# Four changes of instruction order in a two-layer attention and state-space kernel

### What does this kernel compute?

```python
def ssm_mixer(h, hc, w_in, conv_w, conv_b, dt_bias, a_log, d_skip, norm_w, w_out, need_ctx):
    def prep(u):
        z, xbc, dt = split_cols(u @ w_in, SSM_SPLITS)
        xbc = silu(dwconv_centered(xbc, conv_w, conv_b))        # three taps along the tokens
        xs, Bm, Cm = split_cols(xbc, [D_INNER, GROUPS * N, GROUPS * N])
        dt = softplus(dt + dt_bias)
        return z, xs, Bm, Cm, dt
    ...
    # per chunk of 128 tokens, forward and backward, the context chunks first
    y_diag = (C @ B.T * exp(segment sums)) @ x
    y_off  = (C @ state) * exp(acum)
    state  = exp(acum[-1]) * state + B.T @ (w_end * x)
    ...
    y = y_f + y_b + d_skip * xs
    return gated_rms_norm(y, z, norm_w) @ w_out                 # norm within each group

x = x + gt * rms_norm(y, norm_post)
```

### Which lines change?

Four things move; no operation is added or taken away.

- On PE, `y_diag(0)` of a group goes from behind the state product of step 4 to the end of step 3: ahead of that product, and in the last group also ahead of `out1_fill(0)`.
- On ACT, in chunk 1 of a group that has a successor, `conv_lat(G, 1)` and the weight copy `ssm_hi(2 * g + 3, 0, 0)` go from ahead of `y_out` and `squares` to between `squares` and `y_norm`.
- On ACT, from `k = FILL1` (4) on, the load issued behind `y1_hi(k)` is that of `k + 2` instead of `k + 1`; that of 5 goes out before the last `y_out` of the last group. (`y1_load(k + 2)` waits for `y1_lo(k)` of DVE, which frees the buffer.)
- On DVE, `h1_ctx_split(0)` goes ahead of the last `out_added` of layer 0, which before preceded it.

```diff
--- before.py
+++ after.py
@@ -1014,8 +1014,10 @@
 
             act.wait_ge(s_y_loaded[k % 2], 16 * (HEADS // 2 + k // 2 + 1))
             A_.activation(Y1hi[:, k, :], Y1raw[:, k % 2, :], ACT.Copy).then_inc(s_y_hi, 1)
-            if 1 <= k < HEADS - 1:
+            if 1 <= k < FILL1:
                 y1_load(k + 1)
+            elif FILL1 <= k < HEADS - 2:
+                y1_load(k + 2)
 
         def tokens_out(g, i):
             act.wait_ge(s_tokens_transposed, 3 * g + i + 1)
@@ -1084,9 +1086,6 @@
                     cb_hi(g, c + 1)
                 if c < LT - 2:
                     decays(g, c + 2)
-                if c == 1 and not last:
-                    conv_lat(G, 1)
-                    ssm_hi(2 * g + 3, 0, 0)
                 if c == 2 and not last:
                     conv_ctx(G, 2)
                     conv_tanh(G, 1)
@@ -1098,6 +1097,9 @@
                 if c:
                     y_out(g, c - 1)
                 squares(g, c)
+                if c == 1 and not last:
+                    conv_lat(G, 1)
+                    ssm_hi(2 * g + 3, 0, 0)
                 y_norm(g, c)
             if not last:
                 conv_tanh(G, 2)
@@ -1105,6 +1107,8 @@
                 tokens_out(G, 0)
                 ssm_hi(2 * g + 3, 2, 0)
                 conv_tanh(G, 3)
+            if last:
+                y1_load(FILL1 + 1)
             y_out(g, LT - 1)
 
         tokens_out(0, 0)
@@ -1443,6 +1447,14 @@
             dve.wait_ge(s_sum_of_squares, TT + t1)
             V_.tensor_scalar(vvar[:, 2, t0:t1], ssq[:, 0, t0:t1], 1.0 / D_MODEL, EPS, ALU.mult, ALU.add).then_inc(s_variance, 1)
 
+        def h1_ctx_split(half):
+
+            k = slice(half * KT // 2, (half + 1) * KT // 2)
+            dve.wait_ge(s_h_scaled, KT + half + 1)
+            V_.tensor_copy(h1hi[:, k, 0:CTX], HSc[:, k, :]).then_inc(s_h_hi, 1)
+            dve.wait_ge(s_h_hi, KT + half + 1)
+            V_.tensor_tensor(h1lo[:, k, 0:CTX], HSc[:, k, :], f(h1hi[:, k, 0:CTX]), ALU.subtract).then_inc(s_h_lo, 1)
+
         out_first_half(0, Yo)
         V_.scalar_tensor_tensor(gain[:, 1], mod[:, ADA + KT:ADA + 2 * KT, :], 1.0, bcast2(col("pre", KT, KT), KT),
                                 ALU.add, ALU.mult).then_inc(s_gain_columns, 1)
@@ -1460,7 +1472,10 @@
                 dve.wait_ge(s_weight_hi, W_DT + 1)
                 dve.wait_ge(s_weight_lo, W_DT)
                 V_.tensor_tensor(dtlo[:], wraw[:, NR - 1, :, 0:2 * SSM_HEADS], f(dthi[:]), ALU.subtract).then_inc(s_weight_lo, 1)
-            out_added(0, t, X1, Yo)
+            if t < TT - 1:
+                out_added(0, t, X1, Yo)
+        h1_ctx_split(0)
+        out_added(0, TT - 1, X1, Yo)
         V_.tensor_scalar(convh[:], cols[:, COLS["conv_w"][0]:COLS["conv_b"][1]], 0.5, None, ALU.mult).then_inc(s_halved_columns, 1)
         V_.tensor_scalar(normh[:], col("ssm_norm", 0, 16), 0.5, None, ALU.mult).then_inc(s_halved_columns, 1)
         def group_taps(g):
@@ -1475,14 +1490,6 @@
             dve.wait_ge(s_weight_hi, w + 1)
             V_.tensor_tensor(wlo[:, par], wraw[:, slot], f(whi[:, par]), ALU.subtract).then_inc(s_weight_lo, 1)
 
-        def h1_ctx_split(half):
-
-            k = slice(half * KT // 2, (half + 1) * KT // 2)
-            dve.wait_ge(s_h_scaled, KT + half + 1)
-            V_.tensor_copy(h1hi[:, k, 0:CTX], HSc[:, k, :]).then_inc(s_h_hi, 1)
-            dve.wait_ge(s_h_hi, KT + half + 1)
-            V_.tensor_tensor(h1lo[:, k, 0:CTX], HSc[:, k, :], f(h1hi[:, k, 0:CTX]), ALU.subtract).then_inc(s_h_lo, 1)
-
         def h1_lat_split(k):
 
             dve.wait_ge(s_h_scaled, KT + 2 + k + 1)
@@ -1511,7 +1518,6 @@
         def rows_b(ap):
             return ap.unsqueeze(1).broadcast_to([P, TT, H2_])
 
-        h1_ctx_split(0)
         norm_variance(*NORM_BATCHES[1])
         h1_ctx_split(1)
         ssm_weight_lo(W_SSM, 1, 0)
@@ -2385,10 +2391,10 @@
                 last.then_inc(s_state_added, 1)
                 if i == 2:
                     log_decays(1)
-                if i == STEPS - 1:
+                next_part(i)
+                if i == STEPS - 2:
                     pe.wait_ge(s_tokens_lo, g + 1)
                     y_diag(0)
-                next_part(i)
                 if last_group and i >= 3:
                     out1_fill(i - 3)
             next_part(STEPS)
```

### What does the profiler show before the change?

One profiled execution on the slowest core, in us unless ns is written; L12 is line 12 of the kernel. 1 busy time (PEld: TensorE's weight loads), 2 busy tenths in 40 slices (PEclk: granted clock), 3 DMA queues, 4 the chain that ended last, 5 costly groups with the idle time before them and its releaser, 6 DMA issues.

```text
span 1468.8 us, 23021 instructions
## 1 busy us (share of the span) xinstructions
PE 1361.4 (93%) x8248; PEld 1195.8 (81%) x8248; DVE 938.0 (64%) x1641; ACT 765.8 (52%) x1566; POOL 383.8 (26%) x355
## 2 busy tenths in 40 slices
PE   4999899999999999979997989999999999997797
PEld 4888898798889888868886788988889898886585
DVE  4596666556665656654306788788788877878322
ACT  4432556555555655543316555665756566665331
POOL 0000012112112111202323243424243351434243
PEclk9899999999999999999999999999999999998898
DMA  9254112211112211125403111111111121211531
GB/s 367 90 183 151 44 55 78 76 61 54 54 54 71 90 54 54 55 88 181 169 29 128 40 44 51 64 57 57 48 56 67 43 71 43 71 72 37 207 115 58
DMA packets 37957, 124.41 MB, mean 85 GB/s; under 512 B 5392, under 2 KB 5648, under 8 KB 37904
## 3 DMA queue, kind: packets, MB, share of 16 engines
q1 hardware_dynamic: 33296, 113.21, 22.2%
q10 hardware_dynamic: 4608, 10.49, 2.2%
HBM read 109.00 MB, written 14.68 MB: 84 GB/s over the span
## 4 chain that ended last, share of the span: by engine, by line
PE 68%; DVE 11%; ACT 10%; issue 5%; POOL 2%; DMA 2%; SPq 1%; ACTq 0%; DVEq 0%; POOLq 0%
PE psL L1917 13%; PE psL L2224 7%; PE psS L1902 6%; PE psS L1904 5%; PE psS L1903 5%; PE psC L1917 5%; PE psC L2224 2%; PE psV L1902 2%; PE psT L2063 2%; PE psV L1904 2%; PE psV L1903 2%; ACT X L994 2%; PE psL L1902 2%; PE psL L1904 2%; PE psL L1903 2%
## 5 line engine op out<-in xcount | busy, mean ns | idle before, releaser
L1760 POOL TENSOR_TENSOR wlo<-wraw,whi 128x1024 fp32r<-128x1024 f32 x63 | 151.0, 2396 | 472.8 <-ACT whi L627 398.9
L1917 PE MATMUL psL<-hhi,whi 128*128 128x512 f32 x304 | 123.4, 406 | 0.0
L1917 PE MATMUL psL<-hlo,whi 128*128 128x512 f32 x304 | 122.7, 404 | 0.0
L1917 PE MATMUL psL<-hhi,wlo 128*128 128x512 f32 x304 | 120.5, 397 | 0.0
L2224 PE MATMUL psL<-h1hi,whi 128*128 128x512 f32 x256 | 102.3, 400 | 0.4 <-DVE X L1498 0.4
L2224 PE MATMUL psL<-h1lo,whi 128*128 128x512 f32 x256 | 101.1, 395 | 0.0
L2224 PE MATMUL psL<-h1hi,wlo 128*128 128x512 f32 x256 | 101.1, 395 | 0.0
L1335 DVE TENSOR_REDUCE smax<-psS 128x1 f32<-128x256 f32 (+3 forms) x96 | 68.0, 709 | 50.3 <-PE psS L1904 50.3
L1366 DVE TENSOR_TENSOR PTlo<-psT,PThi 128x256 fp32r<-128x256 f32 (+3 forms) x96 | 68.2, 710 | 48.3 <-ACT PThi L785 47.1
L1880 POOL TENSOR_TENSOR xw<-xt,GP 128x256 f32<-128x256 f32 x80 | 66.8, 862 | 99.3 <-DVE GP L1624 54.9
L627 ACT ACTIVATE whi<-wraw 128x1024 fp32r<-128x1024 f32 x54 | 56.6, 1051 | 63.4 <-PE psV L1904 62.8
(11 more groups left out here) (435 smaller groups left out, 4499.3 us busy)
## 6 DMA issues: line engine op xcount, KB each, us to landing
wraw<-in_w_ssm SPq DMA_DIRECT2D x48, 512.0 KB, 3.2
wraw<-in_w_in SPq DMA_DIRECT2D x40, 512.0 KB, 4.1
wraw<-in_w_out SPq DMA_DIRECT2D x32, 512.0 KB, 4.1
ada<-in_w_ada SPq DMA_DIRECT2D x16, 512.0 KB, 14.4
wraw<-in_w_ada_late SPq DMA_DIRECT2D x16, 512.0 KB, 4.6
X<-in_xc SPq DMA_DIRECT2D x12, 512.0 KB, 9.9
y_spill<-Yst SPq DMA_DIRECT2D x16, 384.0 KB, 2.5
X<-y_spill ACTq DMA_DIRECT2D x16, 384.0 KB, 3.2
```

What stands on the lines that cost most here:

```text
L1760: G_.tensor_tensor(wlo[:, par], wraw[:, slot], f(whi[:, par]), ALU.subtract).then_inc(s_weight_lo, 1)
L1917: last = PE_.matmul(out, a, b, start=i == 0 and not shared, stop=i == 3 * KT - 1, skip_group_check=True)
```

### What were the times without the change?

| what | value |
|---|---|
| time, median of 3 runs | 1475.6 us (1474.73 to 1477.79) |
| the profiled execution, its own time | 1470.52 us |
| its span | 1468.8 us, 23021 instructions |
| PE busy | 1361.4 us, 93% of the span |
| DVE, ACT, POOL busy | 938.0 us (64%), 765.8 us (52%), 383.8 us (26%) |
| granted TensorE clock, mean of the span | 0.978 of full speed |
| the chain that ended last | PE 68%, DVE 11%, ACT 10%, issue 5%, POOL 2%, DMA 2% |

### What was expected?

PE was taken to bound layer 1, so only its stops could be won. Terms: 2.9 - 5.3 - 3.6 + 1.2 = -4.8 us, giving 1470.8 us; expected range 1465 to 1475 us.

### What happened to the run time?

The edit hardly moved the run time (-0.33%).

| | before | changed |
|---|---|---|
| time, median of 20 runs each | 1475.53 us (1471.12 to 1479.89) | 1470.11 us (1465.33 to 1476.89) |
| ratio | | 0.9967, 95% interval 0.9954 to 0.9980 |
| profiled execution, its span | 1470.52 us, 1468.8 us | 1476.89 us, 1475.2 us |

The change makes the kernel about 4.9 us faster (0.33%; the interval is 2.9 to 6.8 us). The execution of the changed kernel that was profiled was the longest of its 20, and it was already 6.5 us behind at 793 us, ahead of any changed instruction; so the two spans are not compared, but stages of the traces. From there on the two profiled executions are almost equally long (676.1 us before, 676.0 us changed): the traces show where time is won and lost, and how much the change wins is known from the 20 runs of each alone.

The account below looks back on a forecast made before the run.

Parts of the forecast that it names:

- The stop before the transposes: In the loop, PE's stop of 0.76 us before the transposes goes in each of seven groups: -5.3 us.
- The later taps of DVE: Strongest way to no gain: DVE's taps, 1.2 us later, cost PE the saved time at the next chunk; 1476.1 us.
- y_diag(0) ahead of state step 4 in the loop: In the loop, PE's 1.02 us stop vanishes, but the off-diagonal product needs Hlo, no earlier: 0 for seven groups.
- y_diag(0) in the last group: In the last group, waiting for Mlo puts state step 4 some 4 us later; 2.9 us reach the off-diagonal product.
- Two loads of y in flight: In the last projection, PE's waits for y (5.9 us) go except the first of 2.3: -3.6 us.
- The context split: Between the layers, split 1.2 us earlier, residual row 1.9 us later; PE starts earlier, waits again midway: +1.2 us.

### Why was the prediction right in sum and wrong in its terms?

The main cause of the gain is the new order on ScalarE in the groups: it squares y in chunk 1 before it turns to a convolution piece and a weight copy, so PE no longer stands before the transposes that need the norm. With this order alone the kernel took 0.9935 of the time before (0.9910 to 0.9960), and with the other three changes without it 1.0001 (0.9984 to 1.0017). The forecast was 1470.8 us, the time is 1470.11. The sum came out because its errors went both ways.

- **The stop before the transposes: right, but too small.** The prediction took off the 0.76 us that PE is shown to stand before the second y transposes of a loop pass, seven times, 5.3 us. With the ScalarE order alone each undisturbed pass became 1.0 us shorter (64.1 to 63.1), 7.0 us for seven. The bracket counts from the end of the product before it, but products start 0.23 us apart and each is shown for 0.39:

```profile
906.06 0.40 PE L2224 MATMUL psL<-h1lo,whi 128*128 128x512 f32 x1
906.29 0.39 PE L2224 MATMUL psL<-h1hi,wlo 128*128 128x512 f32 x1
907.45 0.44 PE L2425 MATMUL psV<-ident,ynm 128*128 128x128 f32 x2 [0.76 <-ACT ynm L975]
907.64 0.48 PE L2224 MATMUL psL<-h1hi,whi 128*128 128x512 f32 x1
```

  In this trace of the kernel before, the transposes were due at 906.29 + 0.23 = 906.52 and started at 907.45, 0.93 us late; the rest is a slower start behind the stop (the next product comes 0.19 us after the transposes, and 0.14 in a pass of the changed kernel). The later taps of DVE, named as the way to no gain, cost PE nothing: no stop appeared behind them.

- **y_diag(0) ahead of state step 4 in the loop: right, 0.** The prediction said that the stop before step 4 would come back before the off-diagonal product, since Hlo had nothing to spare. It did: the stops for the state, 6.1 us in six passes, became stops for Hlo, 6.6 us, and with this move but without the new order on ScalarE a pass stayed at 64.1 us. To take the last wait of one engine is no gain where the next product hangs on the same chain.

- **y_diag(0) in the last group: a loss as forecast, but too small.** The prediction had state step 4 some 4 us later and 2.9 us of this at the off-diagonal product. The stretch from the last token transposes to the first y transposes takes 40.97 to 41.43 us in three traces with the move and 36.54 to 36.56 us in four without it, 4.4 to 4.9 us more; with the old order put back in the last group alone it fell to 36.55 us and the kernel to 0.9912 of the time before (0.9882 to 0.9943). Both sizes were short. State step 4 came 5.2 us later (1337.29 to 1342.47): PE stood 2.9 us for Mlo, and y_diag(0) then took 2.56 us (1335.92 to 1338.48) and not the 1.26 us of the kernel before (1338.07 to 1339.33), as its products started 0.21 us apart instead of 0.11; the granted clock of the stretch is 0.79 (0.91 before), between the levels of 1.2 and 2.4 GHz. And 4.85 us of the 5.2 reached the off-diagonal product: it waits for Hlo, and came 5.05 us after state step 4 where it came 5.38 us after it before, though y_diag(0) no longer stands between the two. The kernel before:

```profile
1337.29 0.35 PE L1902 MATMUL psS<-xwhi,bthi 128*128 128x256 f32 x1
...
1338.07 0.20 PE L1902 MATMUL psS<-xthi,Mhi 128*128 128x64 f32 x1
...
1339.33 0.48 PE L1902 MATMUL psL<-whi,Y1parts 128*128 128x512 f32 x1
...
1342.67 0.47 PE L1902 MATMUL psS<-Hhi,bfhi 128*128 128x512 f32 x1 [1.01 <-POOL Hlo L1887]
```

- **Two loads of y in flight: wrong.** The prediction took 3.6 us off, all waits of PE for y but the first; the stretch from the last y transposes to DVE's first copy of the product takes 46.23 us instead of 46.61. It counted these waits as one kind and gave them all to the depth of the prefetch. The traces show three things. (1) The load of head pair 6 goes out no earlier than before: it needs the buffer of pair 4, whose split stands behind a weight copy that waits for PE; it left 7.41 us after the last y transposes in both kernels, into the DMA burst that the end of the last group releases. (2) ScalarE now waits for DVE's y1_lo before it issues a load. Behind five of the six weight copies in this stretch y1_lo (DVE's split of y) runs under GpSimd's subtraction and takes up to 2.49 us instead of 0.69, so ScalarE falls behind and three new stops of 0.5 to 0.8 us stand in the later chunks. The Trainium skill, page "SBUF — State Buffer", section "SBUF: two separate sides", calls the port pair of VectorE and GpSimd an exclusive lock that the first holds for its whole instruction; the trace agrees, as a y1_lo of 2.42 us began 0.48 us into GpSimd's 2.35 us and ended 0.55 us behind it. (3) With the weights' subtractions moved to DVE, every y1_lo took 0.69 us and those three stops went, but the stop for pair 6 grew from 1.19 to 3.41 us and the stretch stayed at 45.93 us. So the collision is real, but without it the wait for this one load took its place. That the load waits for the burst is argued from the DMA traffic (270 to 420 GB/s while it is under way); no run took the burst away.

- **The context split (DVE's split ahead of the last residual row): right stops, the loss in another place.** The prediction expected an earlier start, a second stop in the middle and +1.2 us. The stops came as said (4.2 and 1.5 us instead of 5.66), but the stretch from the last context transposes to the first latent transposes took 14.6 to 14.7 us in four of five traces with the earlier split and 16.9 in one, against 15.2 and 15.5 in the two without; the first loop pass then took 1.4 to 1.8 us more than in the kernel with the same ScalarE order and without the split. Alone the change measured 0.9990 (0.9971 to 1.0009), no difference. The size was near; the step that failed is where it falls. It was put into the slow first products, but the granted clock of that stretch was 0.88 in the four traces, against 0.78 in the two without (and 0.70 in the fifth, of the whole change). The loss fell in the first pass, where the lower clock came later. Before, it lay in the first 10.42 us of the pass (0.84), which end with a stop of PE for DVE's X. With the split alone these take 10.42 us too, at 1.00, and the stretch behind them, up to the state product that waits for hcur, takes 15.96 us at 0.89 instead of 14.50 at 1.00. Why the lower clock came later is not shown.

The step that the prediction did not have at all: in the trace of the kernel before two of the six later passes took 65.6 us and not 64.1, at a granted clock of 0.97, which none of the six of the changed kernel does. Six times 1.0 us and these 2.9 us make the 9.0 us that the six passes won in the traces.

### What carries over to other kernels?

A stop is worth taking away only if what follows it does not hang on the same chain: follow the engine to its next wait and compare when that operand ends with when the engine would now arrive. When a small chain crosses engines (squares on ScalarE, root on GpSimd, norm on ScalarE), issue its first link before other work of the same engine and let that work cover the crossing. And a deeper prefetch needs its first load to leave earlier: if the buffer it waits for is freed behind the same weights as before, the waits move and do not shrink.

### What did the hardware show that was not expected?

Passes with a spell of low granted clock appear in the six later passes of the kernel before (two of six) and of the kernel with the earlier context split alone (two of six, 65.55 and 65.56 us), and in none of the 30 such passes of the changed kernel and the four other kernels with the new ScalarE order, the new place of y_diag(0), or both. Two passes of the kernel before and two of the changed one, in windows (length, then busy time of PE, PEld, DVE, ACT and POOL with counts, then the granted clock, the DMA share and GB/s):

```profile
1053.85:1119.43 65.58, 63.81 (x410) 57.25 (x409) 52.57 (x83) 41.09 (x96) 24.33 (x31) 0.97 0.17 56
1119.43:1183.56 64.13, 62.36 (x410) 55.79 (x409) 52.58 (x83) 41.08 (x96) 24.35 (x31) 1.00 0.17 57
```

```profile
1060.78:1123.89 63.11, 62.02 (x410) 55.91 (x409) 52.22 (x83) 41.09 (x96) 23.38 (x31) 1.00 0.18 59
1123.89:1186.99 63.10, 62.01 (x410) 55.93 (x409) 52.21 (x83) 41.09 (x96) 23.37 (x31) 1.00 0.17 58
```

Such a spell costs a pass 1.4 us though no stop in it is longer than 1.0 us. All four lie at the same place, right behind the y_diag(0) products (64 columns each) that follow state step 4: in the first pass shown, products of 256 columns start 0.21 us apart from 1078.4 to 1081.2 us and 0.12 apart behind that. It would fit with the ScalarE order alone at 0.9935 and not at the 0.9953 of its seven stops (which its interval, 0.9910 to 0.9960, leaves open), and would explain why the other three changes measured 1.0001 with a last group 4.4 us longer. That the stops cause the spells is not shown: each kernel has one trace, and where the spells fall may be chance.
